# Expert weights in pairs of 2 MB, a ring of eight pairs, earlier residual stores, later LayerNorm rows

## What was changed

Two entries that follow each other become one transfer of 2 MB with rows of 16 KB, laid out so on the host. The ring holds eight pairs: three in the large slots, four in scratch, and one in X, which is free between the residual stores and its reload. TensorE waits for a pair and works on its halves; a place is freed when its pair's second entry is done. The seventh pair waits for h_rows, the eighth also for the first gather and the residual stores. GpSimd issues each residual store right behind the tile that it has finished, ahead of the gathers. The second set of LayerNorm rows is loaded after the first expert stage instead of at its start.

```diff
-NE = 14
+NP = 8
+DEEP = 4
...
+PAIRS = ENTRIES // 2
+def pair_landed(n):
+
+    L, i = n // ENTRIES, n % ENTRIES // 2
+    at = i % NP
+    return at, L * len(range(at, PAIRS, NP)) + i // NP + 1
...
-        deep = [take("moe", ENT) for _ in range(NE - 2 * R)]
-        ents = [ring[i // 2 % R][:, (i % 2) * HALF:(i % 2 + 1) * HALF] for i in range(2, 2 * R + 2)] + deep
+        deep = [take("moe", 2 * ENT) for _ in range(DEEP)]
+        in_x = X[:, :, :].rearrange("p a b -> p (a b)")[:, 0:2 * ENT]
+        pairs = [ring[i % R][:, :] for i in range(1, R + 1)] + deep + [in_x]
...
-        rows = [xg[0], xg[1], deep[-2][:, 0:D], deep[-2][:, D:2 * D], deep[-1][:, 0:D]]
-        HELD = NE - 2
+        rows = [xg[0], xg[1]] + [deep[-1][:, i * D:(i + 1) * D] for i in range(3)]
+        HELD, IN_X = R + DEEP - 1, R + DEEP
...
                 if U_SSD <= u < U_SSD + R:
-                    last = [n for n in range(ENTRIES) if n % NE in (2 * ((j - 1) % R), 2 * ((j - 1) % R) + 1)][-1]
-                    sp.wait_ge(s["ent_done"], last + 1)
+                    last = [n for n in range(PAIRS) if n % NP == (j - 1) % R][-1]
+                    sp.wait_ge(s["ent_done"], 2 * last + 2)
...
-                for i in range(ENTRIES):
+                for i in range(PAIRS):
                     if i < len(before):
                         for name, n in before[i]:
                             sp.wait_ge(s[name], n)
-                    elif i >= NE:
-                        sp.wait_ge(s["ent_done"], ENTRIES * L + i - NE + 1)
+                    elif i >= NP:
+                        sp.wait_ge(s["ent_done"], ENTRIES * L + 2 * (i - NP) + 2)
                     if i == HELD:
                         sp.wait_ge(s["rows_stored"], 16 * NT * (L + 1))
-                    sp.dma_start(ents[i % NE], w_moe[L, i]).then_inc(ent_landed[i % NE], 16)
+                    if i == IN_X:
+                        sp.wait_ge(gathered[0], 16 * (EXPERTS // 2 * L + 1))
+                        sp.wait_ge(s["z_stored"], 16 * NT * (2 * L + 1))
+                    sp.dma_start(pairs[i % NP], w_moe[L, i]).then_inc(pair_sem[i % NP], 16)
...
             def entry_wait(n):
 
-                at, count = entry_landed(n)
-                pe.wait_ge(ent_landed[at], 16 * count)
-                return ents[at]
+                at, count = pair_landed(n)
+                pe.wait_ge(pair_sem[at], 16 * count)
+                return pairs[at][:, n % 2 * ENT:(n % 2 + 1) * ENT]
...
                 gather(16 * L + 1)
-                x_store(b)
-                if L == 0:
-                    ln_load(1)
                 pool.wait_ge(s["z_stored"], 16 * NT * (2 * L + 1))
...
                     nc.gpsimd.tensor_tensor(X[:, t, :], X[:, t, :], ln_gb[:, 1, :], ALU.add).then_inc(s["x_ready"], 1)
+                    x_store(b, t)
...
                 pool.dma_start(srow, ssd_rows.partition_broadcast(P)).then_inc(s["ssdp_loaded"], 16)
+                ln_load(1)
                 nc.gpsimd.memset(raw, 0.0).then_inc(s["halo_zero"], 1)
-                x_store(2)
+                for t in range(NT):
+                    x_store(2, t)
```

More of the change, by code:

```diff
@@ L327, in build @@
         landed = [sem(f"slot_landed{i}") for i in range(R)]
-        ent_landed = [sem(f"ent_landed{i}") for i in range(NE)]
+        pair_sem = [sem(f"pair_landed{i}") for i in range(NP)]
         gathered = [sem(f"gathered{i}") for i in range(2)]
@@ L465, in _ @@
                 load(u)
-            load_experts(0, [[("ada_mm", 24)], [], [("f_mm", NT)], [], [("f_mm", 2 * NT)]])
+            load_experts(0, [[("ada_mm", 24)], [("f_mm", NT)], [("f_mm", 2 * NT)]])
             for u in range(U_SSD, U_SSD + R):
@@ L478, in _ @@
             sp.wait_ge(s["out_mm"], 2 * NT * GROUPS)
-            load_experts(1, [[]] * (2 * R) + [[("out_added", 10 * GROUPS), ("st_out", 32 * GROUPS)]])
+            load_experts(1, [[]] * R + [[("out_added", 10 * GROUPS), ("st_out", 32 * GROUPS)]])
             sp.wait_ge(s["scattered"], 16 * EXPERTS * 2)
@@ L1545, in scatter, with x_store @@
                     .then_inc(s["scattered"], 16)
[L1547 to L1551, removed]
+            def x_store(b, t):
+                pool.wait_ge(s["x_ready"], NT * (b - 1) + t + 1)
+                pool.dma_start(z_rows[t * P:(t + 1) * P, :], (xn if b == 2 else X)[:, t, :]).then_inc(s["z_stored"], 16)
             def moe(L):
@@ L2301 @@
     units[U_PW2:U_PW2 + 2] = blocks(a["conv_pw2_w"][0])
-    experts = np.empty((DEPTH, ENTRIES, P, ENT), np.float32)
+    experts = np.empty((DEPTH, PAIRS, P, 2 * ENT), np.float32)
     both = np.concatenate([a["moe_w_gate"], a["moe_w_up"]], -1)
@@ L2305 @@
         for i, (kind, e, k) in enumerate(STREAM):
+            half = experts[L, i // 2][:, i % 2 * ENT:(i % 2 + 1) * ENT]
             if kind == "gu":
                 w = both[L, e, k * P:(k + 1) * P]
-                experts[L, i] = w.reshape(P, 2, 2, 512).transpose(0, 2, 1, 3).reshape(P, -1)
+                half[...] = w.reshape(P, 2, 2, 512).transpose(0, 2, 1, 3).reshape(P, -1)
             else:
-                experts[L, i] = a["moe_w_down"][L, e, 2 * k * P:2 * (k + 1) * P].reshape(2, P, D).transpose(1, 0, 2).reshape(P, -1)
+                half[...] = a["moe_w_down"][L, e, 2 * k * P:2 * (k + 1) * P].reshape(2, P, D).transpose(1, 0, 2).reshape(P, -1)
     w_in, w_out = a["ssd_in_w"][0], a["ssd_out_w"][0]
```

## What the kernel has to compute

```python
def ec_moe(h, router_w, w_gate, w_up, w_down):
    T = h.shape[0]
    cap = EC_CAPACITY_FACTOR * T // N_EXPERTS
    aff = jax.nn.softmax((h @ router_w).astype(jnp.float32), axis=-1)
    gates, idx = lax.top_k(aff.T, cap)
    xin = h[idx]
    hid = jax.nn.silu(jnp.einsum("ecd,edf->ecf", xin, w_gate)) * jnp.einsum("ecd,edf->ecf", xin, w_up)
    out = jnp.einsum("ecf,efd->ecd", hid, w_down) * gates[..., None].astype(h.dtype)
    return jnp.zeros_like(h).at[idx.reshape(-1)].add(out.reshape(-1, h.shape[-1]))

# every sub-layer:
#   y = layer_norm(ALPHA * y + gate * f(y * (1 + scale) + shift), ln_g, ln_b)
```

## Baseline

| what | value |
|---|---|
| median of three runs | 2173.4 us |
| profiled execution, its own time | 2171.66 us |
| its span in the trace | 2169.8 us |
| mean granted TensorE clock | 0.958 |
| TensorE busy | 1995.2 us (92%) |
| VectorE busy | 1322.5 us (61%) |
| GpSimd busy | 212.9 us (10%) |
| HBM read, written | 522.96 MB, 36.18 MB |
| chain that ended last | PE 62%, DMA 16%, DVE 15%, ACT 4%, issue 3% |

### One profiled run, no edit

The page is one execution under the profiler, slowest core; times in us unless marked ns, Lnnn a source line. Parts: engine busy times, 40 slices in busy tenths (PEclk is TensorE's granted clock), DMA queues, the critical chain, the costliest instruction groups (busy, mean ns, idle before and its releaser), DMA issues.

```text
span 2169.8 us, 37233 instructions
## 1 busy us (share of the span) xinstructions
PE 1995.2 (92%) x16016; PEld 1238.0 (57%) x16016; DVE 1322.5 (61%) x2399; ACT 473.2 (22%) x1094; POOL 212.9 (10%) x176
## 2 busy tenths in 40 slices
PE   6999679999999999978899999999969999999995
PEld 3555257445555343467698697797753555643433
DVE  1899986554455454366676684676955445544534
ACT  2222253200000000053544354245340000000002
POOL 1000001300000000010101101101050000000000
PEclk8999879899999999988999999999989999999997
DMA  7456904899999999923024024131189999999995
GB/s 308 162 207 229 391 0 169 336 405 395 394 404 397 394 405 394 390 71 114 1 98 107 10 108 88 59 104 43 59 342 405 395 395 400 399 395 395 407 402 176
DMA packets 85556, 561.55 MB, mean 259 GB/s; under 512 B 9360, under 2 KB 14496, under 8 KB 29456
## 3 DMA queue, kind: packets, MB, share of 16 engines
q1 hardware_dynamic: 71456, 508.88, 58.6%
q0 software_dynamic: 12496, 45.05, 8.3%
q10 hardware_dynamic: 1440, 5.24, 0.6%
HBM read 522.96 MB, written 36.18 MB: 258 GB/s over the span
## 4 chain that ended last, share of the span: by engine, by line
PE 62%; DMA 16%; DVE 15%; ACT 4%; issue 3%; SPq 0%; ACTq 0%; DVEq 0%; POOLq 0%
PE bank L723 16%; DVE scr L1730 9%; DMA ring<-w_moe 9%; PE bank L725 7%; DMA scr<-w_moe 4%; PE bank L755 3%; PE bank L751 3%; PE bank L879 2%; PE bank L880 2%; PE bank L882 2%; ACT scr L1493 2%; PE bank L758 2%; PE bank L1093 2%; PE bank L1088 2%; PE bank L1089 2%
## 5 line engine op out<-in xcount | busy, mean ns | idle before, releaser
L723 PE MATMUL bank<-scr 128*32 128x512 f32 (+1 forms) x2592 | 377.9, 592 | 6.8 <-DMA scr<-w_moe 6.5
L725 PE MATMUL bank<-scr 128*32 128x512 f32 (+1 forms) x864 | 377.3, 592 | 0.0
L1801 DVE STREAM_TRANSPOSE scr<-scr 32x256 f32<-32x256 f32 x360 | 156.7, 435 | 340.7 <-DMA scr<-h_rows,slot_i 330.2
L723 PE MATMUL bank<-ring,scr 128*32 128x512 f32 (+1 forms) x2016 | 298.7, 598 | 13.4 <-DMA ring<-w_moe 12.2
L725 PE MATMUL bank<-ring,scr 128*32 128x512 f32 (+1 forms) x672 | 298.3, 598 | 0.0
L1262 ACT ACTIVATE tmp<-bank 80x512 f32<-80x512 f32 x64 | 34.4, 587 | 944.0 <-PE bank L725 944.0
L723 PEld LDWEIGHTS bank<-scr 128*32 128x32 f32 (+1 forms) x2592 | 100.3, 106 | 178.5 <-issue 139.8
L1730 DVE SCALAR_TENSOR_TENSOR scr<-scr,par 128x640 f32<-128x640 f32 x240 | 196.6, 881 | 2.1
L1801 DVE STREAM_TRANSPOSE scr<-tmp 32x256 f32<-32x256 f32 x384 | 167.1, 435 | 12.2
L723 PEld LDWEIGHTS bank<-ring,scr 128*32 128x32 f32 (+1 forms) x2016 | 78.2, 106 | 159.2 <-issue 108.6
L751 PE MATMUL bank<-scr 128*32 128x512 f32 (+1 forms) x864 | 149.9, 597 | 5.8 <-issue 5.1
(11 more groups left out here) (309 smaller groups left out, 3802.5 us busy)
## 6 DMA issues: line engine op xcount, KB each, us to landing
scr<-w_moe SPq DMA_DIRECT2D x216, 1024.0 KB, 27.1
ring<-w_moe SPq DMA_DIRECT2D x168, 1024.0 KB, 27.1
ring<-w_stream SPq DMA_DIRECT2D x38, 2048.0 KB, 10.1
ring<-w_stream SPq DMA_DIRECT2D x12, 1024.0 KB, 5.3
X<-z_rows SPq DMA_DIRECT2D x15, 512.0 KB, 6.0
h_rows<-scr ACTq DMA_DIRECT2D x10, 512.0 KB, 5.2
z_rows<-X POOLq DMA_DIRECT2D x10, 512.0 KB, 6.1
ln_gb<-ln_rows POOLq DMA_DIRECT2D x3, 1024.0 KB, 13.6
```

Of the source, the lines that this page charges most:

```text
L723: pe.matmul(bank[b0 + i][g:g + m, :], xin[E % 2][:, k, g:g + m], w[:, i * 512:(i + 1) * 512], start=(k == 0), stop=(k == KC - 1))
L725: ins = pe.matmul(bank[b0 + i][96:96 + n, :], xin[E % 2][:, k, o:o + n], w[:, 3 * 512:4 * 512], start=(k == 0), stop=(k == KC - 1))
L1801: V.transpose(dst[q:q + 32, :, o:o + 32], src[o:o + 32, :].rearrange("p (k c) -> p k c", c=P)[:, :, q:q + 32]).then_inc(done, 1)
```

## A guess before measuring

It took the expert stages as bound by TensorE first and the weight stream at their ends: 2173.4 - 18.7 (idle time) + 3 (stores, LayerNorm rows) = 2157.7, about 1 us less for the clock: 2157 us, range 2147 to 2171.

## Timing with the edit

The edit cost 1.5% of the run time.

| | before | after |
|---|---|---|
| median | 2172.02 us (4 runs) | 2207.74 us (4 runs, 2206.6 to 2210.74) |
| ratio | 1 | 1.0154, 95% interval 1.0135 to 1.0174 |
| span of the profiled execution | 2169.8 us | 2206.2 us |
| chain that ended last | PE 62%, DMA 16%, DVE 15% | PE 42%, DVE 27%, DMA 18% |
| first gather to next-to-last output addition, layer 0 / 1 | 510.8 / 511.5 us | 523.5 / 523.0 us |

The kernel became 1.5% slower. Each expert stage grew by about 12 us, and another 9 us were lost between the two: from the last output addition of layer 0 to the first gather of layer 1 it is 700.4 us (937.03 to 1637.43) where it was 691.3 (922.62 to 1613.95). VectorE's share of the chain of waits grew at the cost of TensorE's, which is the first hint.

What follows compares the result with a forecast made beforehand.

Steps and rivals of the forecast that it cites:

- the 18.7 us that TensorE idled for weights: TensorE's idle time before gate and up matmuls ended by w_moe transfers, both layers; nearly all a faster stream can give.
- Rows of 16 KB move better: Weight stream: 16 KB rows seemed to reach 423 GB/s per full DMA share, against 391 with 8 KB rows.
- The 1 us that the sum took off for a clock that dips less: TensorE's clock in starved stretches: it would dip less, taking about 1 us off the forecast.
- 3 us for the residual stores on GpSimd's path and the LayerNorm rows together: Cost of five store issues (2.7 us) before layer two's first gather, and LayerNorm rows landing beside the residual reload.
- The stream's gain that the prediction saw: Expert stages: moved stores, later LayerNorm rows and 2 MB more ring give 14 us of stream in layer one, 12 in two.
- The prediction's own way to slower: Eighth pair holds the queue; starvation stays, 5 us lost per layer beside the 3: 2186 us; slower had chance 0.10.

## Afterwards

### Why the prediction was wrong

**The direction: a wait that was not there yet.** The prediction said that TensorE and the weight stream set the expert stages, and that behind the 18.7 us that TensorE idled for weights stood TensorE alone. That step failed. The main cause of the slowdown is a third limit that, in the turn read from the trace before, stood only 1.94 us below TensorE: the ring of output addition, gather of a later expert's rows, and VectorE's transposes and copies, one turn for each expert. Weight rows of 16 KB made the gather of 80 rows take 14.1 us instead of 10.2, the turn 33.28 us instead of TensorE's 30.96, and each stage about 12 us longer. Three runs show it: rows of 8 KB in the changed kernel took the gather to 10.8 us and the time from 2207.7 to 2181.2 us; gathers issued one expert earlier, with rows of 16 KB and the gather still at 14.3 us, took it to 2177.7; and pairs of 2 MB with rows of 16 KB, without the other parts of the change, made the kernel before 1.0111 times as long, with the gather at 14.1 us. The profile before held the warning: VectorE waited 330.2 us in total for gathers and then only 0.77 and 1.17 us for TensorE in a turn. An engine that is busy 61% of the time was left out of the account.

**"Rows of 16 KB move better" was false here.** The prediction took it from an earlier stretch of the program, outside the expert stages: 385 GB/s at a DMA share of 0.91 was scaled to 423 at a full share, and set against 391 in a stretch that also has gathers and additions. With every gather issued one expert earlier, so that its length no longer counts, rows of 8 and of 16 KB gave 1.0018 and 1.0021 of the time before, at 399 and 396 GB/s. A rate scaled up by a share that isn't full is a guess, and the two stretches had different work in them.

**The 18.7 us of idle time.** As a bound on what a faster stream can give, the figure was not contradicted, and a good part of that idle time did go: with early gathers in the changed kernel, idle time ended by weights was 7.0 us. But a stage with early gathers took 507.1 and 508.0 us from its first gather to its next-to-last addition, against 510.8 and 511.5 before: 3.6 us less in each, not 9. The stream still moves 396 GB/s, and in layer 0 the first output addition came 66.3 us after the first gather instead of 62.2 while the stream went on; so part of the idle time vanished only because TensorE began later. How large that part is wasn't measured. The 1 us that the sum took off for a clock that dips less had no row behind it: the granted clock of the kernel before was 1.00 from 650 to 800 us, and in the profiled executions its mean fell from 0.958 to 0.948 with the change.

**The stores.** The prediction took 3 us for the residual stores on GpSimd's path and the LayerNorm rows together. The stores moved alone made the first gather of layer 1 come 34.9 us instead of 29.0 after GpSimd's first step, because the five stores of h_rows (the rows to be gathered, in HBM), for which it waits, took 12.9 us instead of 9.0 beside them; they made the first gather of layer 0 come 2.0 us later after that step, and the first addition of layer 0 4.3 us later after its gather: some 12 us, not 3. The five issues themselves (2.7 us) were the small part. The stream's gain that the prediction saw is real, the stretch without starvation reached 743 us instead of 676, and the two nearly cancel: 1.0017 (1.0001 to 1.0032).

**The places for weights.** In the kernel before with early gathers and later LayerNorm rows, two more MB of places in units of 1 MB gave nothing (1.0002, 0.9988 to 1.0016); the same with units of 2 MB was 1.0035 (1.002 to 1.005), so the larger unit takes some 7 us. The prediction's own way to slower was that the eighth pair, in X, holds the queue behind it until the stores and the first gather are done. In the changed kernel this did not happen: that pair was issued 7.0 us after the first gather of layer 0, where the queue of the kernel before went on after 10.5, and TensorE waited for no weights. With the stores left behind the gathers the hold is real, 16.1 us with units of 1 MB and 16.3 with units of 2 MB. That takes about as much stream as the two MB of places add, but it is the same for both units, so it isn't what the larger unit costs; why that unit costs 7 us stays open. For the LayerNorm rows, put back, no gain was measured (1.0176, 1.0159 to 1.0193, against 1.0154, 1.0135 to 1.0174). No version tried is shown to be faster than the kernel before.

So of the 35.7 us between the medians (33 by the ratio of 1.0154), 26.5 went with rows of 8 KB (23 by the ratios) and 30 with early gathers. The rest is the net of the stores, the unit of 2 MB and the stream's gain, which weren't split further.

### What to carry to other kernels

Before a transfer is made coarser, list the small transfers that share the DMA engines with it and find the slack of the ring that each stands in: follow one turn on the engine that waits for it, and see how long that engine then waits for the one thought to be the limit (here 1.94 us in 30.96). If the slack is small, issue the small transfer a turn earlier first; that costs nothing where there is slack (0.9995) and was worth 30 us where there was none. The time that an engine idles for a stream is won back only if the stream becomes faster or starts earlier, so compare the rates of two layouts in stretches with the same mix of work.

### What the runs showed of the hardware

A gather of 80 rows of 4 KB beside a saturated stream of weights took 8.8, 10.8 and 14.1 us with weight rows of 4, 8 and 16 KB, while the first gather of the kernel before, at a DMA share of 0.74, landed in 4.2 us. From 4 to 16 KB that is 0.4 to 0.5 us for each KB of the weight row. An estimate from these rows: at 399 GB/s one of 16 DMA engines moves a KB in 0.041 us, so the gather's time grows by that of some 10 to 12 rows of weights on one engine.

The Trainium skill, in "DMA: Bandwidth & Descriptors", section "Queues, rings and completion order", says that each DMA engine goes round its queues and drains a whole packet, typically 9 to 17 descriptors, before it switches. The three gather times fit that, but no run here shows in which order an engine serves its queues. What hid the longer gather was its earlier issue: at 14.3 us, one expert earlier, it left the turn at 30.96 us.

The stream itself gained nothing from 8 to 16 KB (399 and 396 GB/s at shares of 1.02 and 1.01) and lost some 2% at 4 KB (389 to 390 GB/s at 1.03), where the time was 2198.65 us, against 2181.2 with rows of 8 KB, although the gather was shortest.
